# A short two-byte matmul in front of each of 64 gated expert blocks on one Trainium2 core

### Which function is being tuned?

```python
def peer_ffn(xn, w_query, sub_keys, expert_down, expert_up):
    ...
    best_s, best_pos = lax.top_k(cand_s, PEER_TOPK)
    idx = jnp.take_along_axis(cand_i, best_pos, axis=-1)
    gates = jax.nn.softmax(best_s, axis=-1)
    ...
    def block(args):
        xb, ib, gb = args
        u = expert_down[ib]
        act = jax.nn.gelu(jnp.einsum('tkd,td->tk', u, xb).astype(f32))
        vv = expert_up[ib]
        return jnp.einsum('tk,tkd->td', (gb * act).astype(vv.dtype), vv)
```

### Which lines change?

Every gated block now begins with a two-byte matmul of 128 columns into its own bank. The weights and the columns are the first 64 float32 columns of `i_t`, read as 128 two-byte numbers, since the identity is overwritten by then. The first `wide` matmul starts the bank afresh, so the result is not used. The blocks that are not gated stay as they were.

```diff
                 if short:
-                    M.matmul(ps[:, bank, 0:P], ident_2, ident_2, start=True, stop=True)
+                    two = i_t[:, 0:P // 2].bitcast(BF16) if between else ident_2
+                    M.matmul(ps[:, bank, 0:P], two, two, start=True, stop=True)
...
             def down_blocks(i, gates_at=None, short=True):
                 for j in range(4):
                     pe.wait_ge(down_summed, i * 4 + (j - 3))
-                    t_block(i * 2 + (r0 + j // 2), 2 * (j % 2), j, short and j == 0,
+                    t_block(i * 2 + (r0 + j // 2), 2 * (j % 2), j, gates_at or short and j == 0,
                             (lambda j=j: gates_at(i, j, 0)) if gates_at else None)
```

### What does the profiler show before the change?

One profiled execution on the slowest core, in us unless ns is written; L12 is line 12 of the kernel. 1 busy time (PEld: TensorE's weight loads), 2 busy tenths in 40 slices (PEclk: granted clock), 3 DMA queues, 4 the chain that ended last, 5 costly groups with the idle time before them and its releaser, 6 DMA issues.

```text
span 3206.1 us, 52273 instructions
## 1 busy us (share of the span) xinstructions
PE 3181.8 (99%) x16359; PEld 2698.8 (84%) x16359; DVE 1320.1 (41%) x2536; ACT 1632.4 (51%) x2451; POOL 2860.7 (89%) x2172
## 2 busy tenths in 40 slices
PE   9999999999999999999999999999999999999999
PEld 8787888888888888888888888888888888888887
DVE  5467244444400034656623481577883213111111
ACT  5644544444433465435443445677774555554554
POOL 7887899999899997978788889888888999999999
PEclk9999999999999999999999999999999999999999
DMA  6554555555565654545456555555555655555555
GB/s 231 173 164 148 186 182 186 188 190 187 193 202 190 199 194 141 185 160 167 146 178 209 183 177 190 173 174 171 171 170 183 211 193 192 195 192 195 191 195 183
DMA packets 162450, 588.34 MB, mean 184 GB/s; under 512 B 18192, under 2 KB 18576, under 8 KB 161712
## 3 DMA queue, kind: packets, MB, share of 16 engines
q1 hardware_dynamic: 158336, 572.59, 53.9%
q10 hardware_dynamic: 4016, 14.45, 1.3%
HBM read 582.78 MB, written 4.19 MB: 183 GB/s over the span
## 4 chain that ended last, share of the span: by engine, by line
PE 90%; DVE 4%; POOL 2%; issue 1%; ACT 1%; DMA 1%; SPq 0%; ACTq 0%; POOLq 0%; DVEq 0%
PE ps L2102 28%; PE ps L2106 14%; PE ps L2180 7%; PE ps L2187 7%; PE ps L2182 7%; PE ps L2091 7%; PE ps L2093 7%; PE ps L2092 7%; PE ps L2235 3%; POOL lo L512 2%; DMA raw<-in_stream 1%; PE ps L2230 0%; ACT hi L541 0%; DVE pick L1947 0%; PE ps L2299 0%
## 5 line engine op out<-in xcount | busy, mean ns | idle before, releaser
L512 POOL TENSOR_TENSOR lo<-raw,hi 128x512 fp32r<-128x512 f32 x2168 | 2860.5, 1338 | 337.6 <-ACT hi L541 116.1
L541 ACT ACTIVATE hi<-raw 128x1024 fp32r<-128x1024 f32 x1084 | 1140.0, 1057 | 910.9 <-PE ps L2106 413.7
L2102 PE MATMUL ps<-xx,hi 128*128 128x512 f32 x4288 | 1518.6, 397 | 3.1 <-DVE xx L1152 3.1
L2106 PE MATMUL ps<-xx,lo 128*128 128x256 f32 x4288 | 1202.0, 280 | 2.8 <-POOL lo L512 2.7
L2102 PEld LDWEIGHTS ps<-xx,hi 128*128 128x128 f32 x4288 | 804.9, 188 | 184.1 <-DVE xx L1152 4.9
L2106 PEld LDWEIGHTS ps<-xx,lo 128*128 128x128 f32 x4288 | 810.1, 189 | 4.9 <-POOL lo L512 4.6
L2091 PE MATMUL ps<-hi,hg_h 128*128 128x512 f32 x1024 | 399.0, 390 | 0.0
L2092 PE MATMUL ps<-lo,hg_h 128*128 128x512 f32 x1024 | 398.7, 389 | 0.0
L2093 PE MATMUL ps<-hi,hg_l 128*128 128x512 f32 x1024 | 398.7, 389 | 0.0
L2180 PE MATMUL ps<-hi,xx 128*128 128x512 f32 x608 | 241.1, 396 | 1.5 <-DVE y L1481 1.5
L2182 PE MATMUL ps<-hi,xx 128*128 128x512 f32 x608 | 237.1, 390 | 0.0
(11 more groups left out here) (336 smaller groups left out, 2907.9 us busy)
## 6 DMA issues: line engine op xcount, KB each, us to landing
raw<-in_stream SPq DMA_DIRECT2D x1084, 512.0 KB, 3.3
hx<-in_x SPq DMA_DIRECT2D x4, 512.0 KB, 9.2
wg<-in_w_gates ACTq DMA_DIRECT2D x1, 2048.0 KB, 9.3
bias<-in_rpb ACTq DMA_DIRECT2D x1, 2048.0 KB, 8.0
gbc<-in_gains ACTq DMA_DIRECT2D x2, 1024.0 KB, 6.2
spill<-hx ACTq DMA_DIRECT2D x4, 512.0 KB, 3.8
hx_end<-spill ACTq DMA_DIRECT2D x1, 2048.0 KB, 9.6
out<-hx_end SPq DMA_DIRECT2D x8, 256.0 KB, 3.5
```

The lines of the kernel that those rows point to most:

```text
L512: nc.gpsimd.tensor_tensor(lo[:, k % 2, n], raw[:, k, n], hi[:, k, n].bitcast(F32), ALU.subtract)\
L541: nc.scalar.activation(hi[:, k, :], raw[:, k, :], ACT.Copy).then_inc(hi_done, 1)
L2102: M.matmul(ps[:, b_, :], w_h, xx[:, i_].rearrange("p a t -> p (a t)"), start=first, stop=False)
L2106: return M.matmul(t_bank(b_), w_l, xh[:, i_, :], start=False, stop=last)
```

### How long did it take before?

| | |
|---|---|
| median of 3 runs | 3210.92 us (3209.44 to 3212.26) |
| profiled execution | 3207.85 us, span 3206.1 us |
| TensorE busy | 3181.8 us (99%) |
| GpSimd busy | 2860.7 us (89%) |
| ScalarE busy | 1632.4 us (51%) |
| VectorE busy | 1320.1 us (41%) |
| DMA | 588.34 MB, 184 GB/s |
| granted TensorE clock | 0.999 of full speed |

### What was expected?

TensorE alone was taken to bound the gated stretch: 64 short matmuls cost 7.9 us and the quicker pace returns 2.3 us, +5.6 us, taken as +5. Predicted 3216 us, range 3211 to 3219.5 us.

### Faster or slower?

Change in run time: +0.13%.

The changed kernel takes 3212.61 us (3210.63 to 3216.77), the kernel before, measured beside it, 3209.17 us (3203.75 to 3216.51). The ratio is 1.0013, with a 95% interval of 1.0007 to 1.0019: slower by 2 to 6 us. The profiled execution took 3211.27 us, span 3209.5 us.

The account below looks back on a forecast made before the run.

Parts of the forecast that it names:

- The bound: In the gated stretch TensorE alone sets the time, so whatever lengthens its stream there lengthens the kernel.
- The price: In the gated blocks, each added short matmul costs 0.04 + 0.083 = 0.123 us, 7.9 us for 64.
- part of it might hide behind the gates: Behind the gates part of the short matmul's start may hide, so +5 us was taken instead of +5.6 us.
- What comes back: In gated blocks, quick pace until the next gates returns 2.3 us in all; 4.6 us if through both halves.
- The sum: For the gated blocks, 7.9 - 2.3 = +5.6 us, taken as +5 us.
- The rival: Gated blocks: price 2.6 us, quick pace returns 4.6 us and lasts 16 blocks behind; near 3208.5 us, no separate chance.

### Why was the prediction right?

**The main cause.** TensorE sets the time of the gated stretch, the 64 blocks in which it also builds the gates, and 64 short matmuls were put into its stream there. Each costs about 0.12 us, and less than half of that comes back, since the matmuls behind it run at a quicker pace. The stretch from the first to the last gates grew from 388.8 to 393.0 us. With the short matmul cut to 32 columns, behind which the quicker pace did not come, it took 396.2 us: 7.4 us are the price, and 396.2 - 393.0 = 3.2 us come back where it does.

**The bound.** The prediction took every addition to TensorE's stream there as an addition to the time. That held: the chain of waits shows TensorE alone after the change too, and with two short matmuls in a row the stretch took 400.1 us and the kernel 1.0035 times the one before (1.0022 to 1.0047).

**The price.** The prediction read it from an earlier block as 0.04 us to the next start and 0.083 us in the first pair (a 512-column matmul and the 256-column one behind it), 0.123 us each and 7.9 us for 64. In the gated blocks it was 0.04 and about 0.08 to 0.09 us, and 7.4 us over the 63 short matmuls that lie between the first and last gates. What the prediction left open, that part of it might hide behind the gates, did not happen. That it rests on the columns, as the first explanation after the result had it, is wrong: 32, 96, 128 and 256 columns cost the same to within 0.01 us. Four-byte numbers brought it to 0.107 us only, and a second short matmul in a row added 0.05 to 0.06 us.

This fits a price for getting the four-byte weights of the next wide matmul into the array behind a matmul that does not hide their load. The weight loads (PEld) of the changed kernel agree:

```profile
2163.59 0.10 PEld L2113 LDWEIGHTS ps<-i_t 128*128 128x128 bf16 x1
2163.59 0.20 PEld L2102 LDWEIGHTS ps<-xx,hi 128*128 128x128 f32 x1
2163.71 0.19 PEld L2106 LDWEIGHTS ps<-xx,lo 128*128 128x128 f32 x1
2163.95 0.19 PEld L2102 LDWEIGHTS ps<-xx,hi 128*128 128x128 f32 x1
```

The load for the first wide matmul takes 0.20 us and starts at 2163.59 us, with the short matmul and only 0.04 us ahead of its own matmul (2163.63); the load for the second starts at 2163.95, 0.12 us ahead of its own (2164.07). That this load is the reason was not shown by itself, as no run made it faster; a price for writing the same bank twice in a row, which every variant did, was not tested. The page "TensorE: Matmul & The Clock Gate" of the Trainium skill, section "Back-to-back issue gap", says that the spacing of matmuls is set by weight load and matmul together and gives about 81 ns for 128 columns in a sustained stream. The traces agree with the first, since fewer columns saved nothing; the figure is for a stream that no run here has, and one short matmul among wide ones cost 0.107 to 0.13 us.

**What comes back.** A pair of a 512- and a 256-column matmul runs at 0.347 or at 0.353 us. The prediction expected the quick pace for the half block behind the short matmul, up to the next gates, 2.3 us in all, and its loss at those gates. Both were seen: 0.347 us a pair in that half, 0.353 in the other. The half took 3.143 us with the quick pace and 3.181 without it, 0.037 us, which is 2.4 us. The other 0.8 us of the 3.2 came in the other half blocks, those that begin without a short matmul, which the prediction did not have: 195.7 us became 194.9 for 64, and only in the three kernels with the quick pace (96, 128 and 256 columns). It was not their pace, which stayed at 0.353 us.

That the quick pace came was partly luck. The prediction took it from one earlier block, at 1931 us. Several other blocks of the same trace ran at 0.353 us behind the same short matmul, one of them this:

```profile
1674.07 0.23 PE L2112 MATMUL ps<-cons_sb 128*128 128x128 bf16 x1
1674.11 0.48 PE L2102 MATMUL ps<-xx,hi 128*128 128x512 f32 x1
1674.54 0.40 PE L2102 MATMUL ps<-xx,hi 128*128 128x512 f32 x1
...
1680.19 0.40 PE L2102 MATMUL ps<-xx,hi 128*128 128x512 f32 x1
```

The 16 pairs from 1674.54 to 1680.19 take 5.65 us, 0.353 each. The block that the prediction read ran at 0.354 us in two later kernels (256 columns; a short matmul behind the gated blocks only), whose edits act on later blocks only. In the gated blocks of the changed kernel the quick pace came in 61 of 63 halves; without it the change would have cost the stretch about 7.4 us, as the 32-column matmul did.

**The sum.** The prediction's was +5.6 us, taken as +5; the stretch itself gave +4.2, the kernel +3.4 (3209.17 to 3212.61 us). The forecast of 3216 us also started from 3210.92 us, the median of three runs, 1.75 us above that of the 20 beside the changed kernel. In the stretch the price was a little smaller than forecast and the return larger, by the 0.8 us. Outside it two terms were missing, and they nearly cancel, which is luck. The 16 blocks behind the gated ones took 89.0 in place of 90.7 us, at the quick pace; the prediction had this only in its rival. That the change brought this is not shown: with 96 columns the gated blocks were as quick and these 16 as slow as before, and one execution of each kernel was looked at. The last stage took 1.4 us more. Most of it is one wait of TensorE for GpSimd's rest of a piece of weights, at whose end the next matmul starts 1.31 us behind the last in place of 0.23:

```profile
2519.61 0.39 PE L2093 MATMUL ps<-hi,hg_l 128*128 128x512 f32 x1
2520.92 0.47 PE L2091 MATMUL ps<-hi,hg_h 128*128 128x512 f32 x1 [0.92 <-POOL lo L512]
```

Whether it belongs to the change is open: over eight kernels the last stage took 696.4 to 700.9 us, and the longest of all had no such wait.

**The rival.** The prediction's strongest way to a kernel that is not slower held the price to be 0.04 us and the quick pace to last through both halves and the 16 blocks behind. The first pair's 0.44 us ruled out the first part, the 0.353 us of the other halves the second; the third was seen. Its 3208.5 us does not add up: 3210.92 + 2.6 - 4.6 us, and 1.2 less for the 256 pairs behind, are about 3207.7 us.

### What carries over to other kernels?

Price an added matmul by the distances between starts around one like it in the same stream, up to the second neighbour behind: its own 0.04 us was a third of what it cost. Making it narrower saved nothing here, down to 32 columns, among matmuls with four-byte weights. Before counting on a gain that follows an interruption, look at several such places and not at one. Where an addition both costs and gives back, look for a variant that pays without the return, as the 32-column one did here; the difference sizes both terms.

### What did the runs show of the hardware that was not expected?

A dense stream of 512- and 256-column matmuls holds one of two paces, 0.347 or 0.353 us a pair, until something interrupts it, with the granted clock at 0.999 in both. In the gated blocks two-byte matmuls of 96, 128 and 256 columns were followed by the quick one in 61 or 62 of 63 halves; 32 columns, two of 128 in a row and a four-byte one by the slow one in 61 or more. That is no rule for a kind of matmul: in earlier blocks the same short matmul was followed by either pace, in one trace and between kernels. The 16 blocks behind the gates ran quick in six of the eight kernels, in five of them with no short matmul in front of them. What chooses the pace stays open.
